# Constant products into an unread bank at the end of three of a head's four branch stages

**Trace summary.** The page is one execution under the profiler, slowest core; times in us unless marked ns, Lnnn a source line. Parts: engine busy times, 40 slices in busy tenths (PEclk is TensorE's granted clock), DMA queues, the critical chain, the costliest instruction groups (busy, mean ns, idle before and its releaser), DMA issues. The chain is left out here.

```text
span 6996.8 us, 111926 instructions
## 1 busy us (share of the span) xinstructions
PE 6334.8 (91%) x42814; PEld 5936.6 (85%) x42814; DVE 3596.0 (51%) x6659; ACT 2144.7 (31%) x3174; POOL 0.7 (0%) x6
## 2 busy tenths in 40 slices
PE   7888886988999998999978888869889999989999
PEld 5766765988999997999967767669889999989999
DVE  2442444326778874555424424443267788745554
ACT  2232323213224442222223322232222244422222
POOL 0000000000000000000000000000000000000000
PEclk8988987999999998999989889879999999989999
DMA  2121211223446656444322121112234466564443
GB/s 94 55 53 53 58 50 46 81 87 106 114 119 171 185 165 221 165 174 175 134 81 57 50 61 52 48 47 85 83 110 113 116 176 185 165 220 170 168 175 133
DMA packets 512751, 804.49 MB, mean 115 GB/s; under 512 B 83616, under 2 KB 321184, under 8 KB 494240
## 3 DMA queue, kind: packets, MB, share of 16 engines
q1 hardware_dynamic: 512464, 800.68, 36.3%
HBM read 616.20 MB, written 186.72 MB: 115 GB/s over the span
## 5 line engine op out<-in xcount | busy, mean ns | idle before, releaser
L1555 PE MATMUL ps<-xh,wh 128*128 128x288 f32 x4608 | 1376.5, 299 | 46.5 <-DVE wl L1771 46.5
L1555 PE MATMUL ps<-xl,wh 128*128 128x288 f32 x4608 | 1362.1, 296 | 0.0
L1555 PE MATMUL ps<-xh,wl 128*128 128x288 f32 x4608 | 1357.4, 295 | 0.0
L1971 PE MATMUL ps<-gh,vh 128*128 128x320 f32 (+1 forms) x4096 | 893.9, 300 | 78.1 <-DVE vl L2036 78.1
L1555 PEld LDWEIGHTS ps<-xh,wh 128*128 128x128 f32 x4608 | 867.4, 188 | 49.8 <-DVE wl L1771 47.4
L1971 PE MATMUL ps<-gl,vh 128*128 128x320 f32 (+1 forms) x4096 | 883.7, 297 | 0.0
L1971 PE MATMUL ps<-gh,vl 128*128 128x320 f32 (+1 forms) x4096 | 883.2, 297 | 0.0
L1555 PEld LDWEIGHTS ps<-xh,wl 128*128 128x128 f32 x4608 | 868.5, 188 | 0.0
L1555 PEld LDWEIGHTS ps<-xl,wh 128*128 128x128 f32 x4608 | 867.3, 188 | 0.0
L1971 PEld LDWEIGHTS ps<-gh,vh 128*128 128x128 f32 x4096 | 633.5, 191 | 90.8 <-issue 79.1
L2036 DVE TENSOR_TENSOR vl<-vr,vh 128x512 fp32r<-128x512 f32 x512 | 352.7, 689 | 691.0 <-ACT vh L1991 691.0
(11 more groups left out here) (361 smaller groups left out, 9269.6 us busy)
## 6 DMA issues: line engine op xcount, KB each, us to landing
raw<-in_u SPq DMA_DIRECT2D x256, 512.0 KB, 4.3
vr<-in_v SPq DMA_DIRECT2D x512, 256.0 KB, 2.6
activated<-go SPq DMA_DIRECT2D x256, 288.0 KB, 4.6
coefficients<-wt SPq DMA_DIRECT2D x36, 2048.0 KB, 9.3
gb<-activated SPq DMA_DIRECT2D x64, 1152.0 KB, 6.0
wb<-coefficients SPq DMA_DIRECT2D x64, 1152.0 KB, 8.7
wr<-in_w_cm SPq DMA_DIRECT2D x104, 512.0 KB, 4.3
wm<-in_w_merge SPq DMA_DIRECT2D x32, 768.0 KB, 4.3
```

The lines of the kernel that those rows point to most:

```text
L1555: last = nc.tensor.matmul(out, wp[:, slot, k, :], xp[:, k, cols], start=(k == 0 and wp is T.wh and xp is T.xh), stop=(k == KD - 1 and wp i ...
L1971: last = nc.tensor.matmul(out, vp[:, x % 4, m * P:(m + 1) * P], gp[:, row, col:col + size], start=begins, stop=False, skip_group_check=True)
```

**Starting point.**

| what | value |
|---|---|
| median of 3 runs | 6995.14 us (6993.98 to 6997.35) |
| the profiled execution: its own time | 6998.46 us |
| the profiled execution: span | 6996.8 us |
| TensorE matmuls busy | 6334.8 us, 91% of the span |
| VectorE busy | 3596.0 us, 51% |
| ScalarE busy | 2144.7 us, 31% |
| mean granted TensorE clock | 0.939 of full speed |

**Reference program.**

```python
o_ret  = head_rms_norm(retention_chunked(...), ret_norm)      * silu(r_g)
o_hgrn = head_rms_norm(gla_chunked(...), hgrn_norm)           * silu(h_g)
o_gdn  = head_rms_norm(gated_delta_chunked(...), gdn_norm)    * silu(g_g)
o_diff = head_rms_norm(diff_attn_block(...), diff_norm)       * (1.0 - lam_init)
h = x + sum_b(sigmoid(gate_b) * (o_b @ w_branch_b)) @ w_out
y = h + peer_ffn(rms_norm(h))
```

**Change tried.** A new helper issues `count` products of the constant ones with 288 columns of the normalised input. They write a bank that nobody reads afterwards in that stage, and they signal nobody. The HGRN stage gets 6 of them at its end, the gated delta stage 7, the attention stage 14. In the first two a wait comes ahead of them, for the last reader of the bank that they overwrite.

```diff
+def pe_keep_busy(nc, T, b, count):
+
+    for _ in range(count):
+        nc.tensor.matmul(bank(T, b)[:, 0:HALF], T.ones, T.xn[:, 0, 0:HALF], start=True, stop=True)
...
@@ hgrn_stage
             pe_finish(nc, pe, T, s)
             pe_ahead(nc, pe, T, s, GDN_SLOTS, 7, 1, banks=2)
+            pe.wait_ge(s["taken"], 7)
+            pe_keep_busy(nc, T, 0, 6)
...
@@ gdn_stage
             if more:
                 pe.wait_ge(s["st_ready"], 1)
                 ahead(12)
+            pe.wait_ge(s["s_ready"], 1)
+            pe_keep_busy(nc, T, 2, 7)
...
@@ attention_stage
             last.then_inc(s["o_ready"], 1)
             pe_finish(nc, pe, T, s)
+            pe_keep_busy(nc, T, 0, 14)
```

**Predicted.** It took TensorE to pace the head stages, each ending in a barrier that the added products would hold. Sum: 6995 - 7 + 16 + 33 - 5 = 7032 us, range 7008 to 7052; slower by over 0.2% given 0.81.

**Outcome.** Change in run time: +0.78%.

| | before | after |
|---|---|---|
| median | 6996.25 us (6993.98 to 7005.32, 4 runs) | 7052.33 us (7051.58 to 7053.60, 4 runs) |
| ratio | | 1.0078, 95% interval 1.006 to 1.0095 |
| profiled execution, span | 6996.8 us | 7051.9 us |
| mean granted TensorE clock | 0.939 | 0.945 |

The kernel is 56 us slower, and the whole interval lies above 1. (The two medians of the table alone give 1.0080.) The mean granted clock rose, so the loss as a whole isn't a slower TensorE. The result lies 0.3 us above the upper end of the range on record.

The account below looks back on a forecast made before the run.

Parts of the forecast that it names:

- main cause: At stage ends: TensorE reaches the barrier through a drain, so added products were expected to hold the barrier.
- chief rival: At stage ends: drain lets the barrier go while added products run, near 6945 us; faster by over 0.2% given 0.10.
- 2.1 + 1.8 + 2.7 us in eight heads: If the drain lets the barrier go: worth of each next stage starting at full clock, giving near 6945 us.
- attention term: Attention stage: fourteen products end near 383, VectorE at 378.60; +4.1 us, eight times, +33 us.
- gated delta term: Gated delta: seven products end about 2.6 us behind the old barrier in six heads; clock still lost; +16 us.
- step that failed: HGRN: six products end 1.2 to 1.6 us later, shorter gap gives perhaps 2.1 us back; about -7 us over eight heads.
- -5 us for the last head of a layer: Behind attention: five products stay slow, except where the last head follows without a jump back; about -5 us.

**Why the forecast of slower held, and which terms were off.**

**The forecast was slower, by 37 us; it is 56 us slower.** The main cause was named, and it is what the runs show: the added products outlast the other engines at the end of a stage. Each stage ends in a barrier, where all engines meet, TensorE reaches it through a drain, and the drain ends only with the last added product, even though nobody reads it. After the change the drain of an attention stage ran from 379.1 us to 383.63, the end of the 14th product, while VectorE was through at 379.7. With the products of the attention stages alone the kernel took 7029.69 us, 33 of the 56 us. With 28 products there instead of 14 it took 7082.52, 53 us more, and its attention stages were 54 us longer in the trace: 0.49 us for each of 112 further products, close to the 0.50 us that one takes at full clock (16 in 8.00 us). With 2, 1 and 4 products in the three places, few enough to end before the other engines, it took 6980.77 us against 6997.12 before, 16 us faster. So the products as such cost nothing; the time in which they outlast the others does. With them in all three places their hold alone is about 10 us in HGRN, 20 in gated delta and 33 in attention, by how far TensorE's drain ends behind the last of the others; stretches of higher clock gave part of these 64 us back.

**The chief rival is out.** It said that the drain would let the barrier go while the added products ran, near 6945 us (its own terms, 2.1 + 1.8 + 2.7 us in eight heads, make 6942, and the 2.7 stands in no row of the kernel before). Each drain ended with the last added product instead, and the barrier behind it.

**The attention term held.** The forecast was that 14 products end 4.1 us behind VectorE in each of eight stages, 33 us in all. The eight attention stages are 35.7 us longer.

**The gated delta term was right a stage and short by two stages.** The forecast was 2.6 us of hold in the six heads that compute projections ahead, 16 us, and nothing in the last head of each layer. In the six TensorE's drain ends 2.7 us behind the others. In the last two it does too, by 2.0 and 2.1 us, since the added products there start only when VectorE is through with the state: 4 us that the forecast put at nothing. With that stage's 7 products alone, seven gated delta stages are 1.9 to 2.9 us longer and one is 1.3 us shorter, 17.4 us in all. The forecast that the clock falls in the gap behind it also held: 4.21 us of idle time, and the next stage's eight products still take 5.38 us. Alone, though, this run came to +12.7 us, as the attention stages behind it were 7.0 us shorter. With the products in all three places that return isn't seen.

**The step that failed is the clock that HGRN's six products were to give back, put at 2.1 us a head, -7 us in all with a hold of 1.2 us.** The argument was that an idle gap of 2.37 us behind the retention stage kept the full clock, so a gap of the same length behind HGRN would; of the 2.64 us between slow and full clock it counted 2.1. The hold was 1.3 us, but the gap of 2.3 to 2.8 us lost the clock all the same in seven of eight heads: 16 products took 9.69 us, against 10.64 with the old gap of 4.16 us and 8.00 at full clock. About 1 us a head came back, not 2.1. With the six products alone the HGRN stages were 9.8 us longer and the gated delta stages 5.7 us shorter, +4 us in place of -7. That is 11 of the 19 us missing. Even in the kernel before, one of the eight gaps of 2.36 us behind retention had lost the clock (9.69 us for 16 products), so the row that the argument rests on was no rule.

**The -5 us for the last head of a layer came, and was given back.** The forecast was that attention's products shorten the idle gap ahead of that head, where no jump back to the start of the loop lies between, and that its first products then run at full clock. The gap became 2.68 us instead of 6.67. Its retention stages are 5.5 us shorter, the first five products taking 1.37 us instead of 2.49. But its HGRN stage, starting elsewhere in time, met a slow clock at its start and a longer slow stretch in the middle. Windows of that stage in the kernel before (start and end, us, then busy us and instructions of PE, PEld, DVE, ACT and POOL, then the granted clock, the DMA share and GB/s):

```profile
965.14:985.14 20.00, 19.72 (x99) 16.04 (x100) 15.21 (x36) 8.71 (x22) 0.00 (x0) 1.00 0.48 134
...
999.00:1009.00 10.00, 9.57 (x26) 5.89 (x27) 3.97 (x7) 0.00 (x0) 0.00 (x0) 0.66 0.20 61
```

and after the change:

```profile
981.16:1001.16 20.00, 20.00 (x89) 16.01 (x90) 14.08 (x35) 8.70 (x22) 0.00 (x0) 0.91 0.48 134
...
1015.00:1027.00 12.00, 10.36 (x23) 6.37 (x24) 5.04 (x8) 0.00 (x0) 0.00 (x0) 0.57 0.16 49
```

The first 20 us ran at 0.91 of the clock instead of 1.00, and the slow stretch further on stood at 0.57 over 12 us instead of 0.66 over 10. The HGRN stages of the two last heads are 4.1 us longer each, 1.3 us of which is hold; the rest, 5.5 us for both, takes back what retention had gained. With attention's products alone, where HGRN holds nothing, they were 2.5 us longer each.

These 5.5 us, the 11 us of the failed step, the 4 us in the last heads' gated delta stages and 3 us in attention are more than the 19 us missing; all stages other than the four were 4.1 us shorter.

**What the clock does in a gap is no function of its length here.** With 2 products at the end of HGRN and nothing else, a gap of 3.19 us kept the full clock (16 products in 8.00 us), and one of 3.18 us in the next head lost it (10.88); with 6, a gap of 2.60 us lost it (9.69). With 2, 1 and 4 products in the three places a gap of 2.77 us lost 3.0 us in one head. The heads run the same instructions, so what is left is where the gap lies in time; no run moves that alone. The Trainium skill, "TensorE: Matmul & The Clock Gate", Part 1, says that the chip watches TensorE's activity in step with its own time and not the kernel's, so the number of slow products varies from run to run. The runs agree as far as their times go: of ten runs with 2 products in HGRN alone the slowest, 6984.88 us, had a mean granted clock of 0.942 and the fastest, 6972.10 us, 0.945; of ten with 7 in gated delta alone the slowest, 7020.62 us, had 0.940 and the fastest, 7005.08 us, 0.943. The four runs with 14 products in attention alone stayed within 2 us, all at 0.943.

What stays open is why the attention stages came out 7.0 us shorter with gated delta's products alone. Windows that begin 32 us into the second attention stage, with the same columns, show that a slow stretch in the middle was milder: before,

```profile
613.30:638.30 25.00, 19.09 (x80) 15.76 (x81) 8.35 (x24) 3.87 (x10) 0.00 (x0) 0.73 0.10 33
```

and with gated delta's products alone,

```profile
618.20:643.20 25.00, 18.57 (x95) 15.37 (x95) 8.41 (x24) 5.00 (x15) 0.00 (x0) 0.86 0.11 33
```

The shorter gap ahead of the stage (4.21 us instead of 4.82) doesn't decide it. With 2 products in HGRN alone that gap was 4.82 us as before, and yet one attention stage, the second of the second layer, was 1.4 us shorter, with the same milder stretch:

```profile
4100.25:4125.25 25.00, 18.40 (x93) 15.11 (x91) 8.41 (x24) 5.66 (x16) 0.00 (x0) 0.86 0.11 36
```

With products in all three places the gap was 4.21 us, and no attention stage got anything back. That leaves the shift in time as a reading, which no run tests by itself.

**What to carry to other kernels.**

Work that nobody reads is free only until the slowest other engine has finished its part of the stage: before filling an idle stretch of one engine, look at what that engine must do behind it. Where a stage ends in a drain and a barrier, compare the filler's end with the end of the slowest other engine there, not with the start of the next stage: 14 products held each attention stage by about 4 us, four products held none. A return from the clock that is read off one gap of the same length may not come: here the slow and the fast 16 products lay 2.64 us apart and about 1.0 came back. Such a return is best measured with the filler alone, since one stage's gain of 2.7 us was taken back in the next.

**What the runs showed that was not expected.**

- An idle gap of 2.3 to 2.8 us behind HGRN brought TensorE's clock down from 2.4 to 1.2 GHz for part of the next stage in seven of eight heads, 1.7 us lost each time, while the same length behind retention (2.36 to 2.37 us) kept 8.00 us for 16 products in six of the eight heads of the same execution. The one gap behind HGRN that kept the clock was 2.82 us, one that lost it 2.84 us.
- Two products at the end of HGRN alone make the kernel 14 us faster (ratio 0.9979, 0.9970 to 0.9989), against six that make no difference that can be told. Two end ahead of VectorE, six 1.3 to 1.5 us behind it.
